# Reordering the last third of an eight-core encoder trunk, and a reshaped final norm

### What is the reference?

```python
def layer_ab(x, norm_g, w_in, rel_bias, f_bias, w_out):
    h = rms_norm(x, norm_g)
    proj = h @ w_in                      # 1024 -> q,k,v of A, q,k,v of B, forget logits, gate
    ya = chunked_relbias_attention(...)  # A: own chunk of 64 and 8 before it, learned bias
    yb = forgetting_attention(...)       # B: causal, logits + cumsum(log f)[t] - cumsum(log f)[s]
    y = jnp.concatenate([ya, yb], axis=-1) * jax.nn.silu(gate)
    return x + y @ w_out

def layer_c(x, norm_g, w_in, sinks, w_out):
    h = rms_norm(x, norm_g)
    q, k, v, gate = split_cols(h @ w_in, [1024, 128, 128, 1024])
    y = sliding_window_sink_gqa(rope(q), rope(k), v, sinks)   # window 128, one sink per head
    return x + (y * jax.nn.silu(gate)) @ w_out

def reference(x, ...):
    for i in range(2):
        x = layers[i % 2](x)
    return rms_norm(x, norm_f)
```

### Which lines change?

Words of the five lists are moved from the last windows of layer 0 to the end (the same work, in another order; the order of the DMA issues on SyncE is kept except for the output). The lists' part for the start of layer 1, in TensorE's order before and after:

```diff
-O.0.1.23:a O.0.1.23:b O.1.1.23:a O.1.1.23:b O.1.0.014567:a norm1.1 values.3.4 O.1.0.014567:b KV.0.1:a probs.3.5
-fold.3.4 KV.0.1:b values.3.5 Q1.0.1:a fold.3.5 Q1.0.1:b y.0.23 rot.0 O.1.0.23:a O.1.0.23:b O.0.0.23:a O.0.0.23:b rot.1
-G1.0.1:a G1.0.1:b Q1.1.1:a norm1.0 Q1.1.1:b KV.0.0:a KV.0.0:b G1.1.1:a G1.1.1:b Q1.2.1:a rot.3 rot.2 Q1.2.1:b
-scores1.0 scores1.1 scores1.2 scores1.3 Q1.3.1:a rot.4 probs1.0 Q1.3.1:b G1.2.1:a values1.0 probs1.1 probs1.2 G1.2.1:b
-scores1.4 values1.1 probs1.3 rot.5 G1.3.1:a scores1.5 values1.2 G1.3.1:b values1.3 scores1.6 scores1.7 probs1.4
+O.0.1.23:a O.0.1.23:b O.1.1.23:a O.1.1.23:b O.1.0.014567:a norm1.1 O.1.0.014567:b values.3.4 KV.0.1:a fold.3.4
+probs.3.5 KV.0.1:b values.3.5 Q1.0.1:a fold.3.5 Q1.0.1:b y.0.23 O.0.0.23:a rot.0 O.0.0.23:b O.1.0.23:a O.1.0.23:b
+rot.1 G1.0.1:a G1.0.1:b Q1.1.1:a norm1.0 Q1.1.1:b KV.0.0:a KV.0.0:b G1.1.1:a G1.1.1:b Q1.2.1:a rot.3 rot.2 scores1.0
+scores1.1 Q1.2.1:b rot.4 scores1.2 Q1.3.1:a probs1.0 Q1.3.1:b values1.0 scores1.3 G1.2.1:a probs1.1 probs1.2 scores1.4
+G1.2.1:b probs1.3 rot.5 values1.1 G1.3.1:a scores1.5 values1.2 G1.3.1:b values1.3 scores1.6 probs1.4 scores1.7 y1.0123
```

On GpSimd three of layer 1's sink copies stand earlier:

```diff
-bias.3.4 bias.3.5 lo.19.0 lo.20.0 lo.20.1 lo.21.0 lo.22.0 lo.22.1 lo.23.0 lo.23.1 lo.24.0 lo.24.1 lo.25.0 lo.26.0
-lo.26.1 lo.27.0 sinks.0 sinks.3 lo.28.0 sinks.4 lo.28.1 sinks.5 sinks.6 lo.29.0 lo.29.1 lo.30.0 lo.30.1 sinks.7
+bias.3.4 bias.3.5 lo.19.0 lo.20.0 lo.20.1 lo.21.0 lo.22.0 lo.22.1 lo.23.0 lo.23.1 lo.24.0 lo.24.1 lo.25.0 sinks.0
+lo.26.0 lo.26.1 lo.27.0 sinks.3 lo.28.0 sinks.4 sinks.5 lo.28.1 lo.29.0 sinks.6 lo.29.1 lo.30.0 lo.30.1 sinks.7
```

The last norm: ScalarE takes the root from its own sum of squares and VectorE's partial term, without waiting for VectorE's full variance; VectorE scales 608 columns and ScalarE 416 (before, 512 each), and each part is stored from a queue of its own:

```diff
-                        root(ALONE + OWN)
+                        act.wait_ge(s_part, 1)
+                        act.wait_ge(s_square, OWN + 2)
+                        nc.scalar.activation(sd[:, OWN:OWN + 1], ss[:, OWN + 1:OWN + 2], ACT.Sqrt,
+                                             bias=nt1[:, OWN + 1:OWN + 2], scale=1.0 / DM).then_inc(s_sqrt, 1)
                         act.wait_ge(s_norm, 5 * (ALONE + OWN) + 5)
                         act.wait_ge(s_xw, 2)
-                        nc.scalar.activation(L[:, 1, HALF:], L[:, 1, HALF:], ACT.Copy,
+                        nc.scalar.activation(L[:, 1, SCALED:], L[:, 1, SCALED:], ACT.Copy,
                                              scale=rstd[:, OWN:OWN + 1]).then_inc(s_half, 1)
+                        act.wait_ge(s_half, 1)
+                        act.dma_start(out[:, SCALED:], L[:, 1, SCALED:]).then_inc(s_out, 16)
...
-                        dve.wait_ge(s_xw, 1)
-                        nc.vector.tensor_scalar(L[:, 1, 0:HALF], L[:, 1, 0:HALF], rstd[:, a], None, ALU.mult)\
+                        dve.wait_ge(s_xw, 2)
+                        nc.vector.tensor_scalar(L[:, 1, 0:SCALED], L[:, 1, 0:SCALED], rstd[:, a], None, ALU.mult)\
                             .then_inc(s_hn, 1)
...
-                        sp.dma_start(out[:, 0:HALF], L[:, 1, 0:HALF]).then_inc(s_out, 16)
-                        sp.wait_ge(s_half, 1)
-                        sp.dma_start(out[:, HALF:], L[:, 1, HALF:]).then_inc(s_out, 16)
+                        sp.dma_start(out[:, 0:SCALED], L[:, 1, 0:SCALED]).then_inc(s_out, 16)
```

More of the change, by code:

```diff
@@ L102 @@
 TAIL = min(n for (what, i), n in BLOCK.items() if what == "O")
+SCALED = 608
 SLOTS = 3
@@ L173 @@
 G.3.0:a probs.3.0 fold.2.5 G.3.0:b G.3.1:a G.3.1:b y.1.01 y.0.4567 scores.3.2 y.1.4567 y.0.01 values.3.0 scores.3.3
-O.0.1.014567:a probs.3.1 fold.3.0 O.0.1.014567:b O.1.1.014567:a probs.3.2 values.3.1 scores.3.4 fold.3.1 probs.3.3
-values.3.2 O.1.1.014567:b fold.3.2 scores.3.5 values.3.3 O.0.0.014567:a fold.3.3 y.1.23 O.0.0.014567:b probs.3.4
-O.0.1.23:a O.0.1.23:b O.1.1.23:a O.1.1.23:b O.1.0.014567:a norm1.1 values.3.4 O.1.0.014567:b KV.0.1:a probs.3.5
-fold.3.4 KV.0.1:b values.3.5 Q1.0.1:a fold.3.5 Q1.0.1:b y.0.23 rot.0 O.1.0.23:a O.1.0.23:b O.0.0.23:a O.0.0.23:b rot.1
-G1.0.1:a G1.0.1:b Q1.1.1:a norm1.0 Q1.1.1:b KV.0.0:a KV.0.0:b G1.1.1:a G1.1.1:b Q1.2.1:a rot.3 rot.2 Q1.2.1:b
-scores1.0 scores1.1 scores1.2 scores1.3 Q1.3.1:a rot.4 probs1.0 Q1.3.1:b G1.2.1:a values1.0 probs1.1 probs1.2 G1.2.1:b
-scores1.4 values1.1 probs1.3 rot.5 G1.3.1:a scores1.5 values1.2 G1.3.1:b values1.3 scores1.6 scores1.7 probs1.4
-y1.0123 values1.4 probs1.5 O1.0.1.0123:a O1.0.1.0123:b values1.5 probs1.6 probs1.7 O1.1.1.0123:a y1.45 values1.6
-O1.1.1.0123:b values1.7 O1.1.1.45:a O1.1.1.45:b y1.67 O1.0.1.45:a O1.0.1.45:b O1.0.1.67:a O1.0.1.67:b O1.1.1.67:a
-O1.1.1.67:b last
+O.1.1.014567:a probs.3.1 fold.3.0 O.1.1.014567:b O.0.1.014567:a values.3.1 probs.3.2 scores.3.4 fold.3.1 probs.3.3
+values.3.2 O.0.1.014567:b fold.3.2 scores.3.5 values.3.3 O.0.0.014567:a fold.3.3 y.1.23 O.0.0.014567:b probs.3.4
+O.0.1.23:a O.0.1.23:b O.1.1.23:a O.1.1.23:b O.1.0.014567:a norm1.1 O.1.0.014567:b values.3.4 KV.0.1:a fold.3.4
[3 more added lines that the diff above has]
+G1.2.1:b probs1.3 rot.5 values1.1 G1.3.1:a scores1.5 values1.2 G1.3.1:b values1.3 scores1.6 probs1.4 scores1.7 y1.0123
+values1.4 probs1.5 O1.0.1.0123:a O1.0.1.0123:b values1.5 probs1.6 probs1.7 O1.1.1.0123:a y1.45 values1.6 O1.1.1.0123:b
+values1.7 O1.0.1.45:a O1.0.1.45:b y1.67 O1.1.1.45:a O1.1.1.45:b O1.0.1.67:a O1.0.1.67:b O1.1.1.67:a O1.1.1.67:b last
 """
@@ L198 @@
 V.3.2 hi.14.0 V.3.3 probs.2.4 V.3.7 hi.15.0 Q.3.0 exp.2.5 hi.15.1 probs.2.5 K.3.0 K.3.1 Q.3.1 exp.3.0 K.3.3 hi.16.0
[L199 to L204, removed]
+hi.16.1 K.3.2 probs.3.0 hi.17.0 hi.17.1 exp.3.1 y.1.01 y.0.4567 y.1.4567 y.0.01 G.3.0 hi.18.0 hi.18.1 exp.3.2 G.3.1
+probs.3.1 exp.3.3 probs.3.2 hi.19.0 probs.3.3 exp.3.4 hi.20.0 hi.19.1 exp.3.5 y.1.23 hi.20.1 probs.3.4 hi.21.0 hi.21.1
+square.1 norm1.1 rms.1 hi.22.0 probs.3.5 KV.0.1 hi.22.1 hi.23.1 hi.23.0 y.0.23 rot.0 hi.24.1 hi.24.0 G1.0.1 rot.1
+hi.25.0 norm1.0 square.0 rms.0 hi.25.1 hi.26.0 KV.0.0 hi.26.1 hi.27.0 rot.3 G1.1.1 rot.2 hi.27.1 exp1.0 exp1.1 hi.28.0
+rot.4 hi.28.1 probs1.0 hi.29.0 exp1.2 hi.30.0 probs1.1 exp1.3 probs1.2 hi.29.1 G1.2.1 probs1.3 exp1.4 rot.5 hi.30.1
+hi.31.0 hi.31.1 exp1.5 probs1.4 y1.0123 G1.3.1 probs1.5 hi.32.1 exp1.6 exp1.7 probs1.6 hi.32.0 probs1.7 y1.45 y1.67
 last
@@ L225 @@
 prepare.Q.3.1 prepare.K.3.3 Q.3.1 K.3.3 prepare.K.3.2 added.2.5 lo.16.1 gated.2.5 probs.3.0 rows.3.1 K.3.2
[L226 to L233, removed]
+prepare.G.3.0 y.1.01 y.0.4567 rows.3.2 y.1.4567 y.0.01 lo.17.1 added.3.0 lo.18.0 lo.18.1 G.3.0 G.3.1 gated.3.0
+probs.3.1 rows.3.3 added.3.1 probs.3.2 gated.3.1 rows.3.4 added.3.2 probs.3.3 O.1.1.014567 gated.3.2 added.3.3
+rows.3.5 gated.3.3 lo.19.1 y.1.23 O.0.1.014567 O.0.0.014567 probs.3.4 O.0.1.23 O.1.1.23 lo.21.1 norm1.1 added.3.4
+rms.1 gated.3.4 probs.3.5 O.1.0.014567 added.3.5 gated.3.5 KV.0.1 y.0.23 Q1.0.1 O.0.0.23 rot.0 O.1.0.23 rot.1 norm1.0
+G1.0.1 Q1.1.1 rms.0 prepare.KV.0.0 KV.0.0 lo.25.1 rot.3 rot.2 rows1.0 G1.1.1 rows1.1 Q1.2.1 lo.27.1 rows1.2 rot.4
+probs1.0 added1.0 rows1.3 Q1.3.1 gated1.0 probs1.1 probs1.2 rows1.4 added1.1 G1.2.1 probs1.3 gated1.1 rot.5 added1.2
+gated1.2 rows1.5 added1.3 gated1.3 rows1.6 probs1.4 y1.0123 added1.4 G1.3.1 rows1.7 probs1.5 gated1.4 added1.5
+gated1.5 probs1.6 O1.0.1.0123 probs1.7 added1.6 gated1.6 y1.45 added1.7 gated1.7 O1.1.1.0123 y1.67 O1.0.1.45 O1.1.1.45
 O1.0.1.67 O1.1.1.67 last
```

### Where does the old version spend its time?

How to read it: one execution, slowest core, us unless ns; L and a number is a source line. 1 busy time by engine, 2 the same in 40 slices (tenths; PEclk the granted TensorE clock), 3 DMA queues, 4 the chain that set the end, 5 groups by cost and what they waited for, 6 DMA issues and landing times.

```text
span 370.3 us, 6787 instructions; the slowest of 8 cores (366.9 to 370.3 us)
## 1 busy us (share of the span) xinstructions
PE 351.4 (95%) x2462; PEld 329.6 (89%) x2462; DVE 239.9 (65%) x645; ACT 228.3 (62%) x454; POOL 157.8 (43%) x128
## 2 busy tenths in 40 slices
PE   6599999999999999999999999999999999989992
PEld 5599988899999999999888999999988888979881
DVE  1888867756385556434453963745598798787865
ACT  2568994854476545343444646454887587998952
POOL 0002646500545718250005305660643529787990
PEclk9699999999999999999999999999999999998998
DMA  7999830615433054204140480043757628995301
GB/s 166 323 304 327 274 112 2 168 64 96 160 114 115 6 153 137 50 2 145 35 163 10 112 243 8 12 148 67 252 190 270 186 71 317 294 343 140 122 12 58
DMA packets 19985, 53.42 MB, mean 144 GB/s; under 512 B 5472, under 2 KB 7520, under 8 KB 19952
## 3 DMA queue, kind: packets, MB, share of 16 engines
q1 hardware_dynamic: 19808, 52.96, 46.1%
q10 hardware_dynamic: 144, 0.03, 0.0%
HBM read 51.64 MB, written 0.56 MB: 141 GB/s over the span
## 4 chain that ended last, share of the span: by engine, by line
PE 83%; ACT 5%; DVE 4%; DMA 2%; issue 2%; POOL 1%; SPq 0%; DVEq 0%; ACTq 0%
PE J L724 59%; PE PV L1127 6%; PE T L1026 6%; PE S L1105 6%; DMA xt<-in_xt 2%; PE S L724 2%; PE T L724 2%; ACT W L630 2%; POOL W L635 1%; PE PV L1141 1%; ACT WR L630 1%; DVE L L1179 1%; PE PV L724 1%; PE PV L1398 1%; ACT LP L1407 1%
## 5 line engine op out<-in xcount | busy, mean ns | idle before, releaser
L635 POOL TENSOR_TENSOR W<-WRAW,W 128x1024 fp32r<-128x1024 f32 x45 | 108.1, 2422 | 139.0 <-ACT W L630 138.6
L724 PE MATMUL J<-W,hT 128*128 128x256 f32 x792 | 103.9, 287 | 0.9 <-DVE W L635 0.8
L724 PE MATMUL J<-hT,W 128*128 128x512 f32 (+2 forms) x576 | 101.1, 331 | 0.0
L724 PEld LDWEIGHTS J<-W,hT 128*128 128x128 f32 x792 | 98.3, 193 | 1.7 <-DVE W L635 1.0
L724 PEld LDWEIGHTS J<-hT,W 128*128 128x128 f32 x576 | 88.3, 189 | 7.2
L630 ACT ACTIVATE W<-WRAW 128x1024 fp32r<-128x1024 f32 x48 | 49.3, 1053 | 2.5 <-DMA WRAW<-in_w_in 2.3
L1031 ACT ACTIVATE PT<-T 128x512 fp32r<-128x512 f32 (+2 forms) x56 | 24.6, 485 | 22.3 <-PE T L1026 18.8
L1147 ACT ACTIVATE L<-L,negm 128x640 f32<-128x640 f32 (+2 forms) x24 | 23.3, 971 | 20.5 <-DVE negm L1179 20.4
L1035 DVE TENSOR_TENSOR PT<-T,PT 128x512 fp32r<-128x512 f32 (+2 forms) x56 | 28.6, 546 | 3.1 <-ACT PT L1031 2.8
L635 POOL TENSOR_TENSOR WR<-WRRAW,WR 128x1024 fp32r<-128x1024 f32 x11 | 26.1, 2393 | 9.6 <-ACT WR L630 9.6
L1105 PE MATMUL S<-KX,QX 128*128 128x512 f32 (+2 forms) x96 | 23.6, 353 | 0.0
(11 more groups left out here) (197 smaller groups left out, 575.7 us busy)
## 6 DMA issues: line engine op xcount, KB each, us to landing
WRAW<-in_w_in SPq DMA_DIRECT2D x48, 512.0 KB, 5.8
WRRAW<-in_w_out SPq DMA_DIRECT2D x16, 512.0 KB, 6.9
xt<-in_xt SPq DMA_DIRECT2D x8, 512.0 KB, 12.4
XN<-in_x_rows SPq DMA_DIRECT2D x8, 512.0 KB, 11.6
BIAS_B<-cum_forget SPq DMA_DIRECT2D x8, 512.0 KB, 6.3
HK<-in_ext_bias SPq DMA_DIRECT2D x8, 192.0 KB, 3.5
WVFRAW<-in_w_first SPq DMA_DIRECT2D x4, 264.0 KB, 10.4
X<-in_x_rows SPq DMA_DIRECT2D x2, 512.0 KB, 5.0
```

The lines of the kernel that those rows point to most:

```text
L635: eng.tensor_tensor(parts[LO], raw, parts[HI].bitcast(F32), ALU.subtract)\
L724: mm = nc.tensor.matmul(bank_of(gr)[:, 0:width(gr)], lhsT, rhs, start=(m == 0), stop=(m == per - 1))
```

### How fast was the old version?

| | before |
|---|---|
| time, median of 3 runs | 374.72 us (374.08 to 375.33) |
| the profiled execution's own time | 372.05 us |
| span of the slowest core in it | 370.3 us (all cores 366.9 to 370.3) |
| mean granted TensorE clock, that core | 0.981 |
| PE busy | 351.4 us (95%) |
| PE weight load busy | 329.6 us (89%) |
| VectorE busy | 239.9 us (65%) |
| ScalarE busy | 228.3 us (62%) |
| GpSimd busy | 157.8 us (43%) |
| chain that ended last | PE 83%, ScalarE 5%, VectorE 4%, DMA 2%, issue 2%, GpSimd 1% |

### What did the forecast say?

TensorE's matmuls were taken as the bound, 83% of the chain of waits. Moves -0.3 us and end -0.2 us made -0.5 us; with possible upstream gains, 374.1 us, range 372.6 to 375.5 us.

### What happened to the run time?

The edit cost 1.3% of the run time.

The changed kernel took 379.44 us (median of 4 runs, 379.12 to 379.89), the kernel before 374.56 us on the same chip (median of 4, 374.08 to 375.33): a ratio of 1.0129, 95% interval 1.0107 to 1.0151. It is slower by 4.9 us, where 0.5 us less was forecast. The profiled execution took 379.12 us by its own time, with spans of 373.0 to 376.7 us by core. The trace of the kernel before is of an execution of 372.05 us, 2.5 us under its median here, so the two traces lie 7.1 us apart and not 4.9: what follows compares stretches that begin at the same word, not whole spans.

A forecast was written before the change was run, and what follows sets the result against it.

The forecast's parts named there:

- Its way to the other side: Start of layer 1: scores and transpose hold TensorE up, clock falls longer, nothing returns it, 376.0 us; slower, chance 0.14.
- The sum: Whole kernel: -0.3 us from the moved words and -0.2 us at the end, together -0.5 us.
- the cost of a lower clock: TensorE, start of layer 1: about 1 us of clock at stake to win; a fall only in the slower way.
- 1 to 1.5 us of gains: Later in the layer and around layer 0's output: earlier sink copy, scores, exponentials and rotations close idle gaps.
- the wait for the transpose: Start of layer 1: fourth query group stands behind a transpose needing VectorE's rotation of the third; up to 1 us.
- The wait ahead of the scores: Start of layer 1: TensorE waits for the last key part instead of the weights, about 1 us longer.
- the net of -0.3 us: Moved words: both waits at the start of layer 1 against the gains from earlier words, about -0.3 us.
- The last norm: End of the kernel: gains only what the first store gains, some 0.2 us.
- the root start sooner: Last norm: root can start when the partial term is there, 365.03 instead of 365.35, -0.25 us.
- VectorE's larger share: Last norm: VectorE's scaling grows from 0.49 us at 512 columns to an estimated 0.57 us.
- The second queue: Output store at the end: data flows without a gap for about 1.6 us, so it doesn't shorten it.

The follow-up runs named there:

- The three parts: On the kernel before, each alone: last norm, 1.0006; new order ahead of the last key unit's transposes, 1.0019; new order from them to the end, 1.0099.

### Why was the prediction wrong?

The prediction was 374.1 us against 374.72 us before, in a range of 372.6 to 375.5 us; the change measured 379.44 us against 374.56 us, +1.29%. Its way to the other side (TensorE held up by the scores and by the transpose at the start of layer 1, its clock low for longer, 376.0 us, with a chance of 0.14) is what happened, and was also too small.

Two steps failed. The sum put the cost of a lower clock at nothing, and it measured 2.3 us on half of the cores, more than the waits that set it off. And it set 1 to 1.5 us of gains against the waits, of which no run shows any. A third term, the wait for the transpose, was sized too small.

**The main cause.** Two places in TensorE's list at the start of layer 1: the first two scores ahead of the second half of the third query group, and the transpose of the rotated third group directly behind that half, ahead of the fourth group. With these moved alone in the kernel before, and all else as before, the kernel took 376.15 us against 371.31 us, +1.34%, as much as the whole change. They are enough for the loss, but not all that is wrong with the change: with the two put back in the changed kernel it was still 0.71% slower than before. TensorE runs its words in order, so independent matmuls stood behind two words whose inputs were still on their way through VectorE and ScalarE.

**The wait ahead of the scores: right.** The prediction read from the trace before that the last key part would be ready about 1 us later than the weights. Measured: 1.84 us of waiting instead of 0.80 us.

**The wait for the transpose: named, but sized too small.** The prediction said up to 1 us. With the two places moved alone it was 1.56 us on all eight cores. The rotation on VectorE (three kinds of step, about 1.5 us) can only begin when the group's second half is done, so a transpose directly behind that half waits about as long. Before, the scores of four pairs and the 12 matmuls of the fourth group's first half stood between the two and covered it. In the changed kernel the wait was 1.56 to 2.69 us: there VectorE's rotation also stands behind score rows which wait for ScalarE's gate and its table load of 1.28 us. So its end was set by VectorE, and TensorE waited the longer the sooner it got there: 1.56 us behind matmuls of 2.87 us on core 1, 2.69 us behind the same matmuls at 1.64 us on core 5.

**The clock: the term that the sum put at nothing.** The prediction counted the clock only as something to win, and as a clause of its slower way. With the two places moved alone, all cores had the same 3.4 us of waits in this stretch. Over the 16 us from the last key transposes on (they stand just ahead of layer 1's first scores), the granted clock was 0.89 on three cores, which took 38.3 to 38.5 us from there to the end of the last matmul, and 0.68 on four, which took 40.7 to 40.8 us: 2.3 us for the clock. The waits themselves cost 1.2 us against cores at 0.89 in the kernel before (37.1 to 37.4 us). With eight cores the slowest one counts. The sum of the waits alone doesn't set the level: with the two places put back in the changed kernel TensorE waited 3.2 to 4.1 us between 318 and 345 us, and no core was below 0.89 over its 16 us. The Trainium skill's page "TensorE: Matmul & The Clock Gate", in "Part 1: The HAM clock gate", says that the clock has two levels, 1.2 and 2.4 GHz, set by how busy the engine was recently. The trace agrees: 12 matmuls of one shape took 2.87 us at a granted clock of 0.50, the lower level, behind a wait of 1.84 us, and 1.65 us at 1.00, the upper one.

**The gains set against it: the other step that failed.** The prediction put 1 to 1.5 us of recovered idle time on earlier exponentials, the earlier sink copy and the reordering around layer 0's output. Its own terms did not give the net of -0.3 us either: a wait of about 1 us and one of up to 1 us, less 1 to 1.5 us, is -0.5 to +1 us. No run shows any of the gain in the time. With only the words ahead of the last key transposes moved (around layer 0's output) the kernel took 372.88 us against 372.29 us, +0.19% (1.0001 to 1.0036). With the two places undone in the changed kernel, which keeps all the other moves, it was still 0.71% slower than before (375.31 against 372.29 us). TensorE's waits around layer 0's output (250 to 318 us) did not shrink by the moves there: alone, they raised them from 1.7 us to 2.2 to 2.8 us. The exponentials did come earlier relative to the first scores (3.0 instead of 3.2 us behind their start on core 3), but TensorE had been idle for only 0.5 to 0.75 us behind 345 us, and was for 0.6 us after; there was next to nothing to recover there. The moves also made waits of their own: 0.75 us ahead of an output group of layer 0 and, with the two places back, 1.24 us ahead of the first values and 1.01 us for GpSimd's weights.

**The last norm: right in the trace, too small to see in the time.** The prediction had the root start sooner and VectorE's larger share cost a little, -0.2 us in all. Alone it gave a ratio of 1.0006 (0.9982 to 1.0029). In the traces the root starts 0.25 us sooner, VectorE's 608 columns take 0.54 us (0.57 us was estimated), and the part of the span behind the last matmul shrank from 6.8 to 7.0 us to 6.6 to 6.8 us. The second queue didn't shorten the transfer, which flows at about 350 to 430 GB/s either way. This agrees with the Trainium skill, "Trainium Kernel Development and Optimization", section "Key Constraints": DMAs issued from several queues share the same 16 DMA engines, and only the issue time is saved.

**What stays open.** With the two places back, about 0.5% of the loss remains that the moves around layer 0's output (0.19%) don't explain. It was read from rows and not isolated. The place of ScalarE's gate is not its main cause: with the gate also back in its old place the ratio was 1.0084, against 1.0071 with the two places alone put back.

In the changed kernel's one profiled execution some time was lost ahead of every moved word. At 230 us VectorE had done the same instructions as before, and was 1.7 us later on the mean of the eight cores (0.9 us earlier to 4.0 us later), with a granted clock of 0.92 to 0.95 in the first 100 us, where it was 0.97 to 1.00. In the six other kernels run, each with a part of the change, that mean is within 0.5 us and the clock 0.97 to 0.98. Between 250 and 290 us the clock was 0.93 to 0.97 on six cores; the kernels with the same order up to there show 1.00. Whether this belongs to the change or to the session in which it was timed is not known: the whole change was never timed beside its parts. The three parts, timed singly in another session, sum to 1.24% of its 1.29%, so the loss does not rest on it.

### What carries over to other kernels?

On a full in-order engine, price each moved word by when its input is ready against when the engine would arrive, and keep independent matmuls between a producer and the word that needs its result after a detour over other engines (here 1.5 us of rotation between the query group and its transpose). A wait on TensorE can cost more than its length: where the clock already dips on some cores before the change, add the clock's price at the lower level, and take the core that falls furthest, since it sets the time. Count a gain behind such a wait only if the rows show idle time there to be won.

### What was not expected of the hardware?

With only the two places of TensorE's order moved, all eight cores ran the same words and had the same 3.4 us of waits, and yet they split: three had a granted clock of 0.89 over 16 us and took 38.3 to 38.5 us to the end of the last matmul, four had 0.68 and took 40.7 to 40.8 us, and one lay between (0.79, 39.9 us). Nor was it the length of the waits that told the cores apart: in the changed kernel two cores waited 5.0 us between 318 and 345 us and stood at 0.89, and four waited 4.1 to 4.4 us and stood at 0.68. Even in the kernel before, the same stretch ran at 1.00 on four cores (36.0 to 36.5 us) and at 0.89 on the other four (37.1 to 37.4 us).
